# Sample indexer of a sparse-attention decoder step: the sums over heads as four matmuls in four column groups

## The diff under test

Four sums of a batch are no longer issued one by one between the scores. They are issued together, behind the transpositions of the next batch. Each uses 32 columns of `wrow` instead of 64 and writes 32 partitions, a column group of its own, of one PSUM bank: bank 2 for batches 0 to 3, bank 3 for batches 4 to 7. The sum for the 8 new keys stays as it was, in bank 4, but reads a buffer of its own, `inew`. The ring of relu buffers grows from three to five. The copy to `sscore` becomes eight copies of 32 x 512. The semaphore `is_summed` counts batches instead of sums, and the first projection slot behind the indexer (banks 0 and 1) is issued ahead of the wait for that copy.

```diff
@@ -37,6 +37,7 @@
 
 CHUNK = 2 * PAGE
 KRING, VRING = 5, 6
+IRING = 5
 NCH = PAST // CHUNK
 N_CHUNK = DB * NCH
 N_SCORE = NCH + 1
@@ -210,7 +211,9 @@
         in_c = Place(OFF_C)
         ikraw = in_c("ikraw", [P, 4, 4 * HD])
         ikT = in_c("ikT", [P, 2, NKEY])
-        irelu = in_c("irelu", [P, 3, 512])
+        irelu = in_c("irelu", [P, IRING, 512])
+        inew = in_c("inew", [P, 2, DT])
+        assert in_c.offset <= OFF_M
         in_c = Place(OFF_C)
         DH = in_c("DH", [P, NPOOL, NT], F32R)
         DL = in_c("DL", [P, NPOOL, NT], F32R)
@@ -565,7 +568,7 @@
                         slot(2 * i + (first + j), j, columns(win_v, i * (2 * P) + (col + j * P)))
 
 
-            sp.wait_ge(is_summed, 5 * DB)
+            sp.wait_ge(is_summed, DB)
             sp.dma_start(staterow[:, :], state_pool[0].rearrange("b t c -> (b t) c")).then_inc(state_in, 16)
             for n in range(NPOOL):
                 slot(S_UP + n, n % 2, columns(win_v, C_UP + up_tile(n) * P))
@@ -929,7 +932,8 @@
                 else:
                     pe.wait_ge(is_relu, 5 * b + j - 3)
 
-            for b in range(DB):
+            def turn_index_keys(b):
+
                 for c in range(4):
                     n = 9 * b + c
                     wait_work(n)
@@ -939,14 +943,7 @@
                                                    ikraw[:, c, j * HD:(j + 1) * HD], ident)
                     last.then_inc(ik_turned, 1)
 
-                def add_heads(c):
-                    pe.wait_ge(is_relu, 5 * b + c + 1)
-                    if b == 0 and c == 0:
-                        pe.wait_ge(psum_read, S_K)
-                    o, w = CH[c]
-                    nc.tensor.matmul(PS[0:NS, c, 0:w], wrow[:, b * NS:(b + 1) * NS],
-                                     irelu[:, (5 * b + c) % 3, 0:w], start=(b == 0), stop=(b == DB - 1)
-                                     ).then_inc(is_summed, 1)
+            def score_index(b):
 
                 for c, (o, w) in enumerate(CH):
                     n = 9 * b + 4 + c
@@ -959,13 +956,30 @@
                         pe.wait_ge(qis_copied, IH)
                     nc.tensor.matmul(PS[:, work(n), 0:w], qis[:, b, :], ikT[:, b % 2, o:o + w],
                                      start=True, stop=True).then_inc(is_scored, 1)
-                    if c:
-                        add_heads(c - 1)
-                add_heads(4)
-
-
+
+            def add_heads(b):
+
+                pe.wait_ge(is_relu, 5 * b + 5)
+                if b == 0:
+                    pe.wait_ge(psum_read, S_K)
+                first = b * NS + QUAD * (b // 4)
+                for c in range(4):
+                    nc.tensor.matmul(PS[QUAD * c:QUAD * (c + 1), 2 + b // 4, 0:512], wrow[:, first:first + QUAD],
+                                     irelu[:, (4 * b + c) % IRING, :], start=(b % 4 == 0), stop=(b % 4 == 3),
+                                     skip_group_check=True)
+                nc.tensor.matmul(PS[0:NS, 4, 0:DT], wrow[:, b * NS:(b + 1) * NS], inew[:, b % 2, :],
+                                 start=(b == 0), stop=(b == DB - 1), skip_group_check=True).then_inc(is_summed, 1)
+
+            for b in range(DB):
+                turn_index_keys(b)
+                if b:
+                    add_heads(b - 1)
+                score_index(b)
+            add_heads(DB - 1)
+
+
+            mm(S_K, S_K, 0)
             pe.wait_ge(ss_copied, 1)
-            mm(S_K, S_K, 0)
             mm(S_K + 1, S_K + 1, 1)
 
             def turn_head(s, j, t, rotated=True):
@@ -1399,9 +1413,13 @@
                             n = 9 * b + 4 + c
                             m = 5 * b + c
                             act.wait_ge(is_scored, m + 1)
-                            if m >= 3:
-                                act.wait_ge(is_summed, m - 2)
-                            nc.scalar.activation(irelu[:, m % 3, 0:w], PS[:, 5 + n % 3, 0:w], ACT.Relu,
+                            k = 4 * b + c
+                            if c < 4 and k >= IRING:
+                                act.wait_ge(is_summed, (k - IRING) // 4 + 1)
+                            elif c == 4 and b >= 2:
+                                act.wait_ge(is_summed, b - 1)
+                            dst = irelu[:, k % IRING, :] if c < 4 else inew[:, b % 2, :]
+                            nc.scalar.activation(dst, PS[:, 5 + n % 3, 0:w], ACT.Relu,
                                                  scale=IDX_SCALE).then_inc(is_relu, 1)
                 if S_K <= s < S_V:
                     act.wait_ge(roped, s)
@@ -1817,8 +1835,11 @@
                         v.tensor_copy(ikT[:, b % 2, c * 512:(c + 1) * 512], PS[:, 5 + n % 3, :]).then_inc(ik_copied, 1)
                     v.tensor_copy(ikT[:, b % 2, PAST:NKEY], kiT[:, SEQ + b * DT:SEQ + (b + 1) * DT]
                                   ).then_inc(ik_new, 1)
-                dve.wait_ge(is_summed, 5 * DB)
-                v.tensor_copy(sscore[:, 0:PAST].rearrange("p (c n) -> p c n", c=4), PS[0:NS, 0:4, :])
+                dve.wait_ge(is_summed, DB)
+                for half in range(2):
+                    for c in range(4):
+                        v.tensor_copy(sscore[QUAD * half:QUAD * (half + 1), c * 512:(c + 1) * 512],
+                                      PS[QUAD * c:QUAD * (c + 1), 2 + half, :])
                 v.tensor_tensor(sscore[:, PAST:NKEY], PS[0:NS, 4, 0:DT], cst[0:NS, K_NEW:K_NEW + DT], ALU.add
                                 ).then_inc(ss_copied, 1)
                 dve.wait_ge(ss_copied, 1)
```

## The program it belongs to

```python
def index_scores(qi, ki, wi):
    s = jnp.einsum('bqhe,bse->bqhs', qi, ki, preferred_element_type=jnp.float32) * (IDX_DIM ** -0.5)
    return jnp.einsum('bqhs,bqh->bqs', jax.nn.relu(s), wi.astype(jnp.float32))

def sparse_attn_sample(q, k, v, qi, ki, wi, cache_k, cache_v, cache_idx_k, page_table, layer):
    ...
    ik_past = cache_idx_k[layer, page_table].reshape(B, past, IDX_DIM)
    ik_all = jnp.concatenate([ik_past, ki], axis=1)
    qpos = past + jnp.arange(T)
    sc = index_scores(qi, ik_all, wi)
    sc = jnp.where((jnp.arange(L)[None, :] <= qpos[:, None])[None], sc, -jnp.inf)
    _, idx = lax.top_k(sc, topk)
```

## Baseline

| | before |
|---|---|
| time, median of 3 runs | 3045.44 us (3041.55 to 3045.44) |
| profiled execution | 3044.38 us, span 3042.7 us |
| TensorE (matmul) busy | 2931.6 us, 96% |
| VectorE busy | 1725.2 us, 57% |
| ScalarE busy | 920.6 us, 30% |
| GpSimd busy | 369.7 us, 12% |
| sums over heads (line 947), 512 keys | 64 records, 34.7 us busy |
| scores (line 960), 512 keys | 64 records, 35.2 us busy |
| transpositions of index keys (line 938) | 128 records, 19.6 us busy |
| 317 to 409 us | TensorE busy 83.25 of 92.00 us, granted clock 0.96 |

### Its profile

How to read it: one execution, slowest core, us unless ns; L and a number is a source line. 1 busy time by engine, 2 the same in 40 slices (tenths; PEclk the granted TensorE clock), 3 DMA queues, 4 the chain that set the end, 5 groups by cost and what they waited for, 6 DMA issues and landing times.

```text
span 3042.7 us, 58044 instructions
## 1 busy us (share of the span) xinstructions
PE 2931.6 (96%) x23629; PEld 2772.8 (91%) x23629; DVE 1725.2 (57%) x2255; ACT 920.6 (30%) x1306; POOL 369.7 (12%) x153
## 2 busy tenths in 40 slices
PE   6999899999999998998899999999999999999998
PEld 5999379999977776998899999999999999999997
DVE  4556359789554444015877777777777643333234
ACT  4222212111144444112433333333333322212122
POOL 4333323333200001332000000000000000000000
PEclk9999999999999999998899999999999999999999
DMA  6322224333399998531232332323233263433332
GB/s 214 83 69 69 82 76 106 106 83 93 106 338 399 405 403 320 167 114 45 91 119 99 121 103 95 121 98 118 98 108 112 94 212 90 120 100 110 90 85 83
DMA packets 399866, 421.92 MB, mean 139 GB/s; under 512 B 12008, under 2 KB 351321, under 8 KB 397201
## 3 DMA queue, kind: packets, MB, share of 16 engines
q1 hardware_dynamic: 385221, 407.89, 40.9%
q10 hardware_dynamic: 12436, 7.62, 0.8%
q0 software_dynamic: 2048, 4.20, 0.5%
HBM read 384.83 MB, written 35.06 MB: 138 GB/s over the span
## 4 chain that ended last, share of the span: by engine, by line
PE 78%; DMA 4%; DVE 2%; SPq 1%; issue 1%; ACT 0%; DVEq 0%; ACTq 0%
PE PS L1255 32%; PE PS L818 20%; PE PS L1283 18%; DMA kpage<-in_cache_k 3%; PE PS L1078 3%; PE PS L1105 1%; PE PS L1139 1%; DVE MC L2196 0%; PE PS L1099 0%; PE PS L1163 0%; PE PS L1066 0%; PE PS L1119 0%; DVE X L2171 0%; PE PS L1045 0%; SPq L586 0%
## 5 line engine op out<-in xcount | busy, mean ns | idle before, releaser
L1255 PE MATMUL PS<-MC,hl 128*128 128x288 f32 x7392 | 991.1, 296 | 23.1 <-DVE MC L2196 10.1
L1255 PEld LDWEIGHTS PS<-MC,hl 128*128 128x128 f32 x7392 | 989.7, 190 | 24.5 <-issue 14.7
L1283 PE MATMUL PS<-GHL,w2hl 128*128 128x288 f32 x4224 | 564.4, 296 | 3.8 <-DVE GHL L2268 3.8
L1283 PEld LDWEIGHTS PS<-GHL,w2hl 128*128 128x128 f32 x4224 | 563.3, 189 | 4.8 <-DVE GHL L2268 4.8
L818 PE MATMUL PS<-HH,wh 128*128 128x288 f32 (+1 forms) x2112 | 462.7, 301 | 15.3 <-DVE HL L1777 4.5
L818 PE MATMUL PS<-HH,wl 128*128 128x288 f32 (+1 forms) x2112 | 454.0, 297 | 0.0
L818 PE MATMUL PS<-HL,wh 128*128 128x288 f32 (+1 forms) x2112 | 453.6, 297 | 0.0
L1583 ACT ACTIVATE hl<-fraw 128x1024 fp32r<-128x1024 f32 x264 | 280.0, 1061 | 483.6 <-PE PS L1255 350.9
L2097 DVE TENSOR_TENSOR hl<-fraw,hl 128x1024 fp32r<-128x1024 f32 x264 | 330.6, 1252 | 124.6 <-ACT hl L1583 120.6
L736 POOL TENSOR_TENSOR wl<-raw,wh 128x2048 fp32r<-128x2048 f32 x66 | 303.9, 4605 | 613.8 <-ACT wh L1309 600.0
L818 PEld LDWEIGHTS PS<-HH,wh 128*128 128x128 f32 (+1 forms) x2112 | 339.5, 188 | 26.6 <-issue 9.7
(11 more groups left out here) (199 smaller groups left out, 2286.0 us busy)
## 6 DMA issues: line engine op xcount, KB each, us to landing
kpage<-in_cache_k SPq DMA_DIRECT2D x128, 512.0 KB, 7.5
vpage<-in_cache_v SPq DMA_DIRECT2D x128, 512.0 KB, 7.2
raw<-in_w_in SPq DMA_DIRECT2D x50, 1024.0 KB, 5.7
fraw<-in_w_gate SPq DMA_DIRECT2D x22, 2048.0 KB, 8.1
fraw<-in_w_up SPq DMA_DIRECT2D x22, 2048.0 KB, 8.1
w2raw<-in_w_down SPq DMA_DIRECT2D x64, 704.0 KB, 4.8
raw<-in_w_out SPq DMA_DIRECT2D x16, 1024.0 KB, 6.0
h_keep<-sg SPq DMA_DIRECT2D x22, 576.0 KB, 2.8
```

The costliest lines, as they stand in the source:

```text
L1255: last = nc.tensor.matmul(out, weights[:, w, k * P:(k + 1) * P], MC[i][:, h, k, :], start=(i in (0, 1, 3, 4) and k == 0 and w + h == 0), s ...
L1283: last = nc.tensor.matmul(pair(t)[:, n, :], w2hl[t % 2][:, w, f * P:(f + 1) * P], GHL[q % 2][:, h, f, n * HALF:(n + 1) * HALF], start=(f = ...
```

## Measured

Run time stayed within half a per cent, down by 0.26%.

The kernel after the change takes 3037.16 us (median of 11 runs, 3023.74 to 3042.81), the kernel before 3044.10 us (median of 11 runs, 3040.85 to 3049.25). The ratio is 0.9974, 95% interval 0.9964 to 0.9985: faster by 6.9 us or 0.26%, half of the 13.5 us that were forecast. The profiled execution took 3038.59 us with a span of 3036.9 us.

What follows compares the result with a forecast made beforehand. TensorE sets the pace in the indexer before the change, GpSimd's page issues after it. Savings of 11.1 (batches), 2 (tail) and 2.4 us (copy wait) sum to 15.5, taken as 13.5: 3032 us, range 3027 to 3038.

Steps and rivals of the forecast that it cites:

- Four sums in four column groups run at the same time: Indexer batch: the four 512-key sums, 1.07 us each, end together; about three times 1.03 us and the waits around them go.
- TensorE's own batch: TensorE's work per indexer batch falls to some 7.5 us: 2.4 transpositions, 1.1 sums, 3.9 scores.
- The chain of page issues: GpSimd issues eight page loads per indexer batch, 1.14 us each; with landing and release this limits it at about 9.3 us.
- the batches up to the seventh: Indexer: 6 batches save 1.85 us each, 11.1 us in all.
- case against: Indexer: new idle of some 1.8 us a batch halves TensorE's clock; 7.5 us become 15, time 3068 us; slower given 0.03.
- The first batches save nothing: Start of the indexer: batch 1 already waits for its pages, so only 6 batches save time.
- the last one waits as before: Last indexer batch: the 4.02 us wait for a page behind the weight loads stays.
- The tail: Last batch's wait to last sum, 11.45 us, loses some 2 us; the 2.45 us score-copy wait before the next projection goes.
- Behind the stage the time only shifts: Projections behind the indexer: bound by TensorE, they only shift.
- pages that land later: Indexer: some of the 15.5 us sum is likely lost to later-landing pages, so 13.5 is taken.

## Afterwards

### Why the prediction was right in its direction and half wrong in its size

**The main cause.** The change takes about 3.4 us of TensorE's work out of each batch, and most of it is not gained, because the batches then wait for the key pages that two queues issue one by one, and behind some of these waits TensorE works at a lower clock. With four page loads merged into one, from fixed pages without the page table, the changed kernel took 3006.96 us with 7.05 us a batch; the unchanged kernel with the same merged loads took 3034.06 us with 10.46. That is 27.1 us for the change where pages are no limit. With the single page loads it was 6.9 us (3044.10 to 3037.16), and a batch only went from 11.13 to 10.66 us.

**Four sums in four column groups run at the same time.** This held. The forecast put them and the small sum at 1.1 us a batch; the four took 1.06 us at the full clock, against 3.65 us for four deferred sums without column groups. This agrees with the Trainium skill, TensorEngine Tiling (Array Packing), Key Properties, which says that different tiles can load weights and multiply in parallel. TensorE's own batch was forecast at 7.5 us; with the merged loads it measured 7.05.

**The chain of page issues becomes the limit.** The mechanism held, its size did not: 9.3 us a batch were forecast, 10.66 measured, so that the batches up to the seventh brought 2.8 us instead of 11.1. This is the term that failed. The forecast took the chain for GpSimd's issues back to back, eight of 1.14 us, with next to nothing for landing and release, and TensorE at its full clock. The issues did take 1.15 us each, but in the trace after the queue still stands idle for 2.0 to 2.9 us (0.6 of it the usual step between issues) ahead of each of batches 2 to 7 but one, so that its batches began 9.2 to 11.7 us apart. The code refills a buffer only when its transposition is done, and that transposition comes late: it waits for a page of the other queue (a wait of 3.68 us ended at 348.40 with a page of SyncE's), or TensorE is slow. The kernel before was not free of the chain either: its batch was 0.67 us longer than with merged loads.

**The clock was named as a tail risk and left out of the likeliest case.** The forecast's case against was that the new idle time halves TensorE's clock; it gave that as an all-or-nothing case at 3068 us. It came in part. The granted clock between 328 and 383 us fell from 1.00 to 0.87. Behind a wait of 3.7 us the four sums took 1.94 us and not 1.06, and from the start of the sums to the next batch's first transposition it was 7.16 us (329.64 to 336.80) against 4.89 at the full clock (339.20 to 344.09). The likely loop is that slow transpositions free the buffers later, so the next pages come later, and TensorE waits again. With a useless matmul of 0.86 us ahead of two of the four transposition groups of a batch, the clock was 1.00, the batch 9.70 us and the time 3032.07 us, 5.1 us less in spite of 12 us of added work. By that run 0.96 of the 1.36 us that a batch missed went with the clock, and 0.4 are left for the chain and the added work together. The split is rough: in the trace of the kernel whose only difference is a wait behind the last batch, the same batches took 10.31 us at a clock of 0.91, only 0.6 us over the 9.70; the kernel with the useless matmuls ran on another chip, and the intervals of the two ratios to the kernel before (0.9943 to 0.9990 and 0.9964 to 0.9985) overlap. The Trainium skill, TensorE: Matmul & The Clock Gate, section "HAM oscillation — how this bites in real kernels", describes a matmul kernel that waits for a transfer in every step and starts each step at the lower clock. The rows here agree in part: the sums ran slow in four of the eight batches, not in each.

**The first batches save nothing, the last one waits as before.** Held. Up to the fourth transposition group of batch 1 it was 14.33 us before and 14.40 after. The wait for the last page, which the forecast put down to the weight loads on their way, was to stay at 4.0 us; it was 5.04. From its issue to its first use that page took 5.4 us (390.37 to 395.78), where the last of batch 4 took 2.26; that the weight loads are the reason was not tested.

**The tail.** Held: some 2 us from the last pages to the last sum and 2.4 us for the wait that goes were forecast; 2.4 and 2.45 us were measured, together 4.85. It is the larger part of what the change brought in the profiled execution, 4.85 of 7.61 us. With the next projection put back behind the copy the kernel took 3043.40 us, no different from the kernel before (ratio 0.9998, 0.9988 to 1.0007). The column layout costs eight copies of 5.58 us in all in place of one of 2.28, and only the reordered slot hides them. The layout also makes the reordering possible: the sums leave banks 0 and 1 free for that slot.

**Behind the stage the time only shifts.** Held: from the next projection's first matmul to the feed-forward part it was 1023.2 us before and 1022.7 after.

**The number.** The forecast was 3032 us with a range of 3027 to 3038. The measured 3037.16 us lie inside it by 0.8 us, less than the runs scatter (3023.74 to 3042.81), so that the range held is partly luck: the gain forecast was 13.5 us, the gain measured 6.9. The forecast's sum was 15.5 us, and 2 were taken off for pages that land later; the batches alone missed by 8.3.

### What to carry to other kernels

When a change takes work off the engine that sets the pace, look for the next limit in the queue that feeds it, and follow that chain around: issue, landing, use, release of the buffer. If the engine's new share of idle time comes in waits of some microseconds, check what its clock does behind them, since slow work in a loop with single buffers can lengthen the loop itself. The cheap test here was to merge the loads from fixed pages: it gave 30.2 us on top of the change and told what the change is worth alone, though a kernel that has to follow the page table can't use it as it stands.

### What the hardware showed that I had not expected

- Added work made the kernel faster: 14 matmuls of 0.86 us, and 3037.16 us became 3032.07, on another chip, where the kernel before took 3044.78 us (3044.10 on the first). The runs also lie closer: 3031.64 to 3033.47 (5 runs) against 3023.74 to 3042.81 (11 runs) for the kernel after. The mean granted clock of a whole execution was 0.984 to 0.986 with the added work. Without it, it was 0.979 in the two longest of the 11 runs and 0.984 and 0.983 in the second and third shortest, but 0.980 in the shortest. That the spread comes from where the clock falls in each execution was not tested.
- A transfer of 256 KB landed 3.8 us after its issue on GpSimd's queue and 3.2 us on SyncE's (medians between 312 and 365 us), one of 64 KB after 2.1 and 1.9 us (medians between 312 and 392 us). Each issue of a single page with its number read from the table cost 1.14 us of GpSimd's queue, so four single pages cost more than one transfer of four (4.6 us of issues and then 2.1 to land, against 3.8).
- A copy of 32 x 512 out of PSUM on VectorE took 685 ns (eight in 5.58 us), as the copy of 128 x 512 to `ikT` did (689 ns): a quarter of the partitions saves nothing.
